# Moving the issue of the first expert's gate and up weights ahead of half of the bias rows' loads

### What does this kernel compute?

```python
h = rmsnorm(x, norm1);  proj = h @ w_in
att = diff_attention(...);  pool = pool_mixer(...)
x = x + concat(att, pool) @ w_out
hf = rmsnorm(x, norm2)
logits = hf @ w_router + b_router          # top 4 of 32, softmax of the four
# for each expert e, its tokens in blocks of 128 rows:
g = hf[tok] @ w_gate[e] + b_gate[e];  u = hf[tok] @ w_up[e] + b_up[e]
g = min(g, 7);  u = clip(u, -7, 7)
y = ((u + 1) * g * sigmoid(1.702 * g)) @ w_down[e] + b_down[e]
out[tok] += gate * y
return rmsnorm(x + out, final_norm)
```

### What was edited?

The four issues of the first expert's gate and up weights (2 MB each) move from behind the whole loop of stores to behind the sixth store, ahead of the second 18 bias loads and the last three stores. They keep the wait for the last product of the output projection (s_p2) and get one for its last sums (s_u), which the stores of later tiles had covered. The down weights' issues stay behind the loop.

```diff
             for i in range(TT + 1):
                 sp.wait_ge(s_x1, 2 * min(i, TT - 1) + 2)
                 sp.dma_start(acc_rows[i * P:(i + 1) * P, :], xv[:, i % TT, :]).then_inc(s_accin, 16)
...
                     sp.wait_ge(s_bpout, 16)
+                if i == 5:
+                    sp.wait_ge(s_p2, OUT_SECOND + 5 * OUT_PAIRS)
+                    sp.wait_ge(s_u, OUT_SUMS + 7 * OUT_PAIRS)
+                    for half in range(2):
+                        for m in range(2):
+                            load_gu(m, half, 0)
                 if 4 <= i < 6:
                     bias_rows(2 * i - 8)
                     bias_rows(2 * i - 7)
-            sp.wait_ge(s_p2, OUT_SECOND + 5 * OUT_PAIRS)
-            for half in range(2):
-                for m in range(2):
-                    load_gu(m, half, 0)
             for half in range(2):
                 load_dn(half, 0)
```

### Where does the old version spend its time?

The page is one execution under the profiler, slowest core; times in us unless marked ns, Lnnn a source line. Parts: engine busy times, 40 slices in busy tenths (PEclk is TensorE's granted clock), DMA queues, the critical chain, the costliest instruction groups (busy, mean ns, idle before and its releaser), DMA issues.

```text
span 2143.2 us, 35540 instructions
## 1 busy us (share of the span) xinstructions
PE 2066.2 (96%) x11420; PEld 901.1 (42%) x11421; DVE 1225.9 (57%) x2399; ACT 645.6 (30%) x1252; POOL 568.8 (27%) x520
## 2 busy tenths in 40 slices
PE   8999999995999999999998999999999999999997
PEld 6547677453333343333333333333333333344343
DVE  3322898486674564467363636626643576566753
ACT  2000888122222332222223223322223122233332
POOL 3181124223322222122132122221212122132223
PEclk9999999996999999999999999999999999999998
DMA  8010200128759777678969686685989868777775
GB/s 306 17 37 16 105 1 1 61 105 324 257 196 309 254 260 272 240 257 305 326 219 354 260 299 236 238 295 188 324 302 375 323 230 291 249 259 258 254 259 190
DMA packets 151905, 485.11 MB, mean 226 GB/s; under 512 B 20288, under 2 KB 37973, under 8 KB 151310
## 3 DMA queue, kind: packets, MB, share of 16 engines
q1 hardware_dynamic: 116192, 444.81, 55.0%
q0 software_dynamic: 33792, 34.66, 8.4%
q10 hardware_dynamic: 1874, 5.02, 0.6%
HBM read 461.26 MB, written 43.09 MB: 235 GB/s over the span
## 4 chain that ended last, share of the span: by engine, by line
PE 88%; DMA 5%; SPq 2%; DVE 1%; issue 1%; ACT 1%; DVEq 0%; POOL 0%; ACTq 0%; POOLq 0%
PE psum L2301 25%; PE psum L2330 15%; PE psum L2070 14%; PE psum L1742 6%; PE psum L2116 5%; PE psum L1848 4%; DMA weights<-in_w_down 3%; PE psum L1881 3%; PE psum L1841 3%; PE psum L1738 2%; PE psum L2027 2%; PE psum L2057 1%; PE psum L2128 1%; PE psum L1890 1%; DMA weights<-in_w_up 1%
## 5 line engine op out<-in xcount | busy, mean ns | idle before, releaser
L787 POOL DMA_INDIRECT residual_rows<-work x184 | 334.2, 1816 | 556.0 <-ACT work L1008 505.6
L2301 PE MATMUL psum<-x,work 128*64 128x512 f32 x1472 | 330.2, 596 | 2.2 <-DVE work L1578 2.2
L2330 PE MATMUL psum<-weights,work 128*128 128x512 f32 x736 | 325.8, 595 | 5.9 <-ACT work L1039 5.9
L2070 PE MATMUL psum<-weights,work 128*64 128x512 f32 (+2 forms) x1536 | 299.1, 595 | 1.1 <-issue 0.6
L1571 DVE TENSOR_TENSOR x<-weights 128x2048 f32<-128x2048 f32 x92 | 206.7, 2288 | 106.8 <-PE psum L2308 68.4
L2301 PE MATMUL psum<-weights,work 128*64 128x512 f32 x1104 | 253.4, 601 | 3.9 <-DMA weights<-in_w_up 3.8
L731 POOL DMA_INDIRECT work<-normed_rows,work x47 | 52.8, 1123 | 635.7 <-PE psum L2027 476.8
L1571 DVE TENSOR_TENSOR x<-weights,x 128x2048 f32<-128x2048 f32 x92 | 208.1, 2282 | 6.2 <-DMA weights<-in_w_up 6.2
L2330 PEld LDWEIGHTS psum<-weights,work 128*128 128x128 f32 x736 | 136.1, 190 | 165.4 <-issue 154.0
L1422 DVE SCALAR_TENSOR_TENSOR work<-psum,work 128x4 f32<-128x4 f32 x47 | 7.3, 156 | 311.9 <-PE psum L2022 311.9
L2301 PEld LDWEIGHTS psum<-x,work 128*64 128x64 f32 x1472 | 101.4, 137 | 195.1 <-issue 184.7
(11 more groups left out here) (309 smaller groups left out, 2619.4 us busy)
## 6 DMA issues: line engine op xcount, KB each, us to landing
weights<-in_w_gate SPq DMA_DIRECT2D x64, 2048.0 KB, 8.5
weights<-in_w_up SPq DMA_DIRECT2D x64, 2048.0 KB, 13.5
weights<-in_w_down SPq DMA_DIRECT2D x64, 2048.0 KB, 8.2
residual_rows<-x SPq DMA_DIRECT2D x9, 512.0 KB, 2.9
normed_rows<-work ACTq DMA_DIRECT2D x9, 512.0 KB, 2.7
x<-in_x SPq DMA_DIRECT2D x8, 512.0 KB, 8.8
weights<-in_w_in SPq DMA_DIRECT2D x16, 256.0 KB, 9.4
weights<-in_w_in SPq DMA_DIRECT2D x8, 512.0 KB, 12.4
```

The lines of the kernel that those rows point to most:

```text
L787: pl.indirect_dma_start(acc_d[:, :], bass.IndirectOffsetOnAxis(dest[:, b:b + 1], 0), yrow[:, b * BLK:(b + 1) * BLK], None, bounds_check=UN ...
L2070: mm = pe.matmul(out.rearrange("p (m n) -> p m n", m=2), xT[:, k, lo:lo + cols], wgu[:, :, k, blk * BLK:(blk + 1) * BLK], start=(k == 0), ...
L2301: mm = pe.matmul(out, tokens[:, k, :], weights[:, :, k, g * BLK:(g + 1) * BLK], start=start and k == 0, stop=ends and k == 3)
L2330: mm = pe.matmul(bank(4 + h), actT[:, k, :], wdn[:, k, h * HALF:(h + 1) * HALF], start=False, stop=(k == DT - 1))
```

### What were the times without the change?

| | |
|---|---|
| median of 3 runs | 2143.32 us (2141.82 to 2144.32) |
| the profiled execution's own time | 2144.91 us |
| its span in the profile | 2143.2 us |
| TensorE busy | 2066.2 us, 96% of the span |
| granted TensorE clock, mean | 0.985 |
| DMA, mean over the span | 226 GB/s |
| chain that ended last | TensorE 88%, DMA 5%, the sync queue 2% |

### What did the forecast say?

The prediction took the first item to be paced by routing, row gathers and its activations; 0.5 to 1.5 us of gain against 0 to 1 us of new wait left nearly nothing in 2143: 2142.4 us, range 2138.5 to 2146.5.

### Faster or slower?

About level: a run takes 0.21% more time than it did.

The changed kernel takes 2148.43 us (median of 15 runs, 2146.34 to 2151.15) against 2143.72 us of the kernel before (15 runs, 2141.00 to 2145.91): a ratio of 1.0021, 95% interval 1.0014 to 1.0028. It is 4.7 us slower.

The account below looks back on a forecast made before the run.

Parts of the forecast that it names:

- they land around 510 to 513: Second 18 bias loads and three stores, queued behind 8.4 MB of weights, were to land around 510 to 513 us.
- a slip of 0 to 2 us: ScalarE's first copy, at 511.82 us before, waits for all bias loads and might come 0 to 2 us later.
- its sum: Whole kernel: 0.5 to 1.5 us of gain against 0 to 1 us of new wait, nearly nothing.
- The gate transfer: First gate weights in the sync queue: issued near 485.4 instead of 495.25 us, about 9.9 us earlier.
- TensorE's wait of 0.51 us for the down weights: First item: down weights issued near 506, landing at 527 to 529 instead of 535 us, removing this 0.51 us wait.
- The gain: Whole kernel: 0.5 to 1.5 us saved, before 0 to 1 us of new wait is set against it.
- The strongest way to the other side: Bias loads land as late as 517 us, ScalarE's first copy and first item slip 5 us; time 2148 us.
- slower by over 0.2%: Whole kernel's time: the outcome of a slowdown beyond 0.2%, given a chance of 0.12.

### Why was the prediction wrong?

**The main cause.** The change put 18 small bias loads behind 8 MB of weights in one queue, and ScalarE waits for all 36 bias loads before it copies the first item's rows, which TensorE has turned (transposed) by then. The copy came at 517.88 us instead of 511.82, with the bias loads named as what it waited for. The second item's gather then went out at 521.53 us instead of 515.97, and the kernel became 4.7 us slower (2148.43 against 2143.72 us, a ratio of 1.0021). With the loads left as late but that wait moved behind the two copies, the kernel took 2142.87 us, 0.9990 of the kernel before (0.9981 to 0.9999): the loss was gone.

**The step that failed: "they land around 510 to 513".** The prediction put the landing of the late bias loads by the bytes ahead of them (8.4 MB at 400 GB/s and about 1.5 MB of others), and so gave ScalarE's copy a slip of 0 to 2 us, of which its sum counted 0 to 1. They landed at 517.87 us, and the slip was 6.06 us. The wait was the right one, its size was wrong. Three things were left out.

- The bytes took longer than counted. The fourth weight transfer, issued at 486.80 us, landed 27.2 us later, at 514.0, where the count had everything there near 510. From 485 to 515 us the DMA engines moved 352 GB/s on average, not 400.
- The sync queue itself was held. The fourth weight transfer's issue took 5.24 us and the first bias load's 6.55 us. Once the queue moved again, each load still had its issue of 0.65 us or more. So the 18 loads took from 492.08 to 512.81 us to issue, 20.7 us, where the kernel before took 12.6 us (480.81 to 493.42).
- The last load needed 5.71 us from the start of its issue to its landing, and so landed 3.9 us after the weights.

No run separates how much of the 6.06 us each of the three carries.

**What was right.** The gate transfer was issued at 485.26 us, 9.99 us earlier, as forecast. TensorE's wait of 0.51 us for the down weights went away, but not as worked out: these weights were to be issued near 506 us and to land at 527 to 529; held up like the bias loads, they were issued from 515.04 us and the last landed at 532.6, still ahead of TensorE, which was later itself. The gain was forecast at 0.5 to 1.5 us in all. With only two of the four weight transfers ahead of the bias loads, where the bias loads came in time, the down weights were issued from 506.12 us and landed by 528.4, and the kernel took 2142.68 us against 2144.28 before: 1.6 us less by the medians, a ratio of 0.9989 (0.9980 to 0.9998). That so little was to be gained fits the trace of before, in which the first item waited for weights only those 0.51 us.

**What was a miss of weight.** The strongest way to the other side was stated as bias loads landing as late as 517 us and a time of 2148 us. That happened, and "slower by over 0.2%" had a chance of 0.12. The trace of before already had a sign, in the issues of the fourth weight transfer and of the two of the down weights:

```profile
498.68 3.28 SPq L522 DMA_DIRECT2D weights<-in_w_up  x1
...
502.00 11.57 SPq L529 DMA_DIRECT2D weights<-in_w_down  x2
```

There, too, an issue with three transfers of 2 MB ahead of it held the sync queue, for 3.28 us, and the next two held it for 11.57 us together. The prediction did not use these issue times for the small loads that now came behind the weights.

**How 6.06 us became 4.7.** The first item's products started 5.56 us late (522.10 against 516.54), the second gather's rows were turned 5.49 us late (530.07 against 524.58), and the second item started 4.46 us late (541.45 against 536.99): part of the rest is the wait for the down weights, 0.51 us, that was no longer there. The spans differ by 4.7 us.

**No second cause in this kernel.** The moved weights did slow other transfers, but off the path. The last two stores of normed rows landed in 8.0 us instead of 2.8 (median), and the first gather's rows were still turned at 510.47 against 510.61 us. The last three residual stores, too, came behind the weights; VectorE's sums of weights that overwrite their rows started 1.89 us after its step before them, against 1.87 in the kernel before. With ScalarE's wait moved, VectorE did stand idle for 6.86 us there, and the loss was gone all the same. With the weights ahead of these stores only, and the bias loads ahead of the weights, VectorE stood idle for 10.28 us in the profiled execution, and the second item started late. The time of that kernel, 2146.30 us (1.0007, 0.9998 to 1.0016), could not be told from the kernel before, so what late stores cost there stays open.

### What carries over to other kernels?

Moving a large transfer ahead in a queue moves everything behind it back, so list what stands behind it, who waits for it by count, and how early that wait is. Count for the small loads not only the bytes ahead but also the issuer's hold-up and then their own issue times, one after the other. Where the bytes ahead cannot shrink, put the wait right ahead of the first reader, or send only as much ahead as leaves the small loads in time (here 4 MB did no harm, 8 MB did).

### What did the runs show of the hardware?

The issue of a 16 KB load, 0.65 us as a rule, took 6.55 us with 8 MB of weights issued ahead of it in the sync queue; with 4 MB ahead the longest issue of a bias load took 2.49 us (a load of 32 KB, 0.65 us as a rule too). The Trainium skill, "DMA: Bandwidth & Descriptors", section "Issuing engines are not separate DMA queues", says that the time to initiate a DMA "is usually small relative to the DMA itself"; that did not hold for this load: its issue alone took longer than the 5.71 us that the last of these loads needed from the start of its issue to its landing, and the measurement decides.

The stores that ScalarE's queue issued landed in 8.0 us (median of two) instead of 2.8 us once the sync queue's weights ran beside them. The same section of the Trainium skill says that transfers started by different engines run on the same 16 DMA engines and interleave; the trace agrees.

Three stores of 512 KB issued right behind 8 MB of weights and ahead of the down weights landed up to 22.5 us after the start of their issue; issued some 13 us later, behind the bias loads, they landed within 6.9 us.
